# A two-layer hybrid trunk: one weight remainder per norm moved from VectorE to GpSimd, and the order around it changed

### Which function is being tuned?

```python
for i in range(2):
    mod = silu(c) @ ada_w[i] + ada_b[i]
    sh1, sc1, g1, sh2, sc2, g2 = jnp.split(mod[:, None, :], 6, axis=-1)
    h = rms_norm(x, norm_mix[i]) * (1.0 + sc1) + sh1
    y = dilated_attention(h, ...) if i == 0 else hgrn2_mixer(h, ...)
    x = x + g1 * y
    h = rms_norm(x, norm_ffn[i]) * (1.0 + sc2) + sh2
    x = x + g2 * ((silu(h @ w1[i]) * (h @ w3[i])) @ w2[i])
```

### Which lines change?

The remainder of unit `base + 1` is made by GpSimd in one piece, for all three norms, in place of VectorE's four quarters. On VectorE the remainder of `base + 2` is made in one piece after the residual of tile 1, where before one quarter of it lay between the two halves of the tile 0 activation split. ScalarE rounds tile 0 of the activations before it rounds unit `base + 2`, not after. On TensorE the tile 0 transposes of the norms q = 2 and 3 come after both column halves of the first k of the last unit, not after one; the tile 1 transposes come after two of the four k of unit `base + 2`, not after one.

```diff
--- before.py
+++ after.py
@@ -393,8 +393,17 @@
                 pool.dma_start(ada_w[:, n % ADA_RING], a["ada_w"][layer, k * P:(k + 1) * P, b * ADA_COLS:(b + 1) * ADA_COLS]
                                ).then_inc(ada_in[n % ADA_RING], 16)
 
+            def split_second(m):
+
+                pool.wait_ge(s["rounded"], m + 1)
+                pool.tensor_tensor(wlo[:, m % RAW, :], raw[:, m % RAW, :], hi_of(m).bitcast(F32), ALU.subtract
+                                   ).then_inc(s["split_second"], 1)
+
             for n in range(2 * KC, ADA_FFN1):
+                if n == ADA_FFN0 + ADA_RING:
+                    split_second(M_FFN0 + 1)
                 ada_load(n)
+            split_second(M_IN + 1)
 
             def rec_diff(half, level):
 
@@ -419,6 +428,7 @@
                 for level in range(1, LEVELS + 1):
                     rec_diff(half, level)
 
+            split_second(M_FFN1 + 1)
             pool.wait_ge(s["r_q"], 2 * LEVELS)
             pool.wait_ge(s["r_mm"], 2 * PRODUCTS)
             for n in range(ADA_FFN1, 2 * ADA_BLOCKS * KC):
@@ -562,9 +572,9 @@
                         continue
                     if q == 2:
                         pe.wait_ge(s["yres_t"], 4 * (q - 1) + 3)
-                    unit(m + 2, hT_hi, hT_lo, 4, 0, 512, third, True, False, tiles=(0,), ks=(0,))
+                    unit(m + 2, hT_hi, hT_lo, 4, 0, 512, third, True, False, tiles=(0,), ks=(0, 1))
                     norm_t(q, 1)
-                    unit(m + 2, hT_hi, hT_lo, 4, 0, 512, third, False, False, tiles=(0,), ks=(1, 2, 3))
+                    unit(m + 2, hT_hi, hT_lo, 4, 0, 512, third, False, False, tiles=(0,), ks=(2, 3))
 
             pv = [0, 0]
 
@@ -829,9 +839,8 @@
                 if f == 0:
                     for j in last[:-1]:
                         last_unit(j, 1)
-                    last_unit(NF - 1, 1, ks=(0,), cols=(0,))
+                    last_unit(NF - 1, 1, ks=(0,))
                     norm_t(2, 0)
-                    last_unit(NF - 1, 1, ks=(0,), cols=(1,))
                     last_unit(NF - 1, 1, ks=(1,))
                 else:
                     for c in range(2):
@@ -966,9 +975,8 @@
             mixed_tile(3, 0, tile_done="y_first")
             mixed_tile(1, 1)
             mixed_tile(2, 1, high=[("r_ohi", 4)], low=[("r_olo", 4)])
-            mixed_tile(3, 1, ks=(0,), cols=(0,))
+            mixed_tile(3, 1, ks=(0,))
             norm_t(3, 0)
-            mixed_tile(3, 1, ks=(0,), cols=(1,))
             mixed_tile(3, 1, ks=(1,))
             ffn(1, M_FFN1)
 
@@ -1164,8 +1172,8 @@
                 qkv_extra(m)
             def after_tile_0(q, base):
 
+                norm_round(q, 0)
                 round_unit(base + 2)
-                norm_round(q, 0)
                 norm_stats(q, 1)
 
             round_unit(M_OUT0 + 2)
@@ -1355,16 +1363,6 @@
                 nc.vector.tensor_tensor(wlo[:, m % RAW, :], raw[:, m % RAW, :], fp(hi_of(m)), ALU.subtract
                                         ).then_inc(s["split"], 1)
 
-            def split_quarters(m, quarters):
-
-                dve.wait_ge(s["rounded"], m + 1)
-                for c in quarters:
-                    cut = slice(c * 512, (c + 1) * 512)
-                    i = nc.vector.tensor_tensor(wlo[:, m % RAW, cut], raw[:, m % RAW, cut], fp(hi_of(m)[:, cut]),
-                                                ALU.subtract)
-                if quarters[-1] == 3:
-                    i.then_inc(s[split_of(m)[0]], 1)
-
             def ada_op(n):
 
                 blk, k = divmod(n, KC)
@@ -1493,9 +1491,9 @@
                                                 ALU.mult, ALU.add)
                 i.then_inc(s["xn_aff"], 1)
 
-            def norm_rest(q, t, groups=range(2)):
-
-                for g in groups:
+            def norm_rest(q, t):
+
+                for g in range(2):
                     dve.wait_ge(s["xn_hi"], 4 * q + 2 * t + g + 1)
                     v = lambda y: y[:, 4 * g:4 * g + 4, t * P:(t + 1) * P]
                     nc.vector.tensor_tensor(v(hT_lo), v(hT), fp(v(hT_hi)), ALU.subtract).then_inc(s["xn_lo"], 1)
@@ -1503,17 +1501,13 @@
             def boundary(q, base, late_head=False):
 
                 residual(q - 1, base - 1, range(2))
-                split_quarters(base + 1, (0, 1, 2))
                 norm_scale(q, 0)
                 if late_head:
                     att_out(LATE + 3)
                 norm_affine(q, 0)
-                split_quarters(base + 1, (3,))
-                norm_rest(q, 0, (0,))
-                split_quarters(base + 2, (0,))
-                norm_rest(q, 0, (1,))
+                norm_rest(q, 0)
                 residual(q - 1, base - 1, range(2, 4))
-                split_quarters(base + 2, (1, 2, 3))
+                split_unit(base + 2)
                 norm_scale(q, 1)
                 norm_affine(q, 1)
                 norm_rest(q, 1)
```

### Where does the old version spend its time?

How to read it: one execution, slowest core, us unless ns; L and a number is a source line. 1 busy time by engine, 2 the same in 40 slices (tenths; PEclk the granted TensorE clock), 3 DMA queues, 4 the chain that set the end, 5 groups by cost and what they waited for, 6 DMA issues and landing times.

```text
span 861.9 us, 10974 instructions
## 1 busy us (share of the span) xinstructions
PE 835.1 (97%) x4254; PEld 697.2 (81%) x4254; DVE 611.7 (71%) x749; ACT 432.4 (50%) x549; POOL 123.7 (14%) x154
## 2 busy tenths in 40 slices
PE   4999999999999999999999999999999999999998
PEld 2778888878878987888888887888888788887886
DVE  4897798787888776577566685787867756644544
ACT  5365464454535666443344366778575635434431
POOL 3000101111110100011010000467810000000000
PEclk9899999999999999999999999999999999999999
DMA  9997888886977835688788755434254567765521
GB/s 320 366 357 249 284 275 269 281 256 219 281 260 241 263 115 189 190 277 294 253 278 267 248 169 173 147 103 143 98 179 129 182 220 244 243 201 170 191 97 50
DMA packets 122103, 188.98 MB, mean 219 GB/s; under 512 B 5683, under 2 KB 91048, under 8 KB 122052
## 3 DMA queue, kind: packets, MB, share of 16 engines
q1 hardware_dynamic: 109796, 146.10, 52.3%
q0 software_dynamic: 12256, 42.18, 14.6%
HBM read 187.18 MB, written 1.09 MB: 218 GB/s over the span
## 4 chain that ended last, share of the span: by engine, by line
PE 81%; DVE 9%; ACT 5%; issue 3%; DMA 1%; POOL 1%; SPq 0%; DVEq 0%; ACTq 0%; POOLq 0%
PE bank L516 66%; PE bank L632 2%; PE bank L738 2%; PE bank L712 2%; ACT whi L980 2%; DVE wlo L1355 2%; DVE acc L1376 1%; PE bank L907 1%; PE bank L585 1%; PE bank L851 1%; PE bank L693 1%; DMA x<-in_x_dram 1%; PE bank L582 1%; PE bank L721 1%; DVE wlo L1363 1%
## 5 line engine op out<-in xcount | busy, mean ns | idle before, releaser
L1355 DVE TENSOR_TENSOR wlo<-raw,whi 128x2048 fp32r<-128x2048 f32 x120 | 278.5, 2326 | 41.1 <-ACT whi L980 41.0
L980 ACT ACTIVATE whi<-raw 128x2048 fp32r<-128x2048 f32 (+1 forms) x124 | 235.6, 1901 | 22.8 <-DMA raw<-in_attn_w_qkv_dram 13.3
L516 PE MATMUL bank<-whi,hT_hi 128*128 128x512 f32 (+1 forms) x728 | 195.5, 392 | 0.9 <-DVE arena L1593 0.9
L516 PE MATMUL bank<-wlo,hT_hi 128*128 128x512 f32 (+1 forms) x752 | 195.0, 382 | 1.3 <-DVE wlo L1363 1.3
L516 PE MATMUL bank<-whi,hT_lo 128*128 128x512 f32 (+1 forms) x728 | 187.5, 380 | 0.0
L516 PEld LDWEIGHTS bank<-wlo,hT_hi 128*128 128x128 f32 x752 | 138.0, 189 | 30.3 <-DVE wlo L1363 2.5
L516 PEld LDWEIGHTS bank<-whi,hT_lo 128*128 128x128 f32 x728 | 133.2, 188 | 26.5
L516 PEld LDWEIGHTS bank<-whi,hT_hi 128*128 128x128 f32 x728 | 130.0, 189 | 27.4 <-issue 3.4
L393 POOL DMA_DIRECT2D ada_w<-in_ada_w_dram x80 | 42.6, 533 | 513.6 <-DVE acc L1376 496.4
L1376 DVE SCALAR_TENSOR_TENSOR acc<-ada_w,cact,acc 128x1024 f32<-128x1024 f32 x80 | 102.3, 1279 | 7.4 <-DMA ada_w<-in_ada_w_dram 5.1
L1216 ACT ACTIVATE arena<-bank 128x256 f32<-128x256 f32 x44 | 14.5, 381 | 166.9 <-PE bank L516 166.9
(11 more groups left out here) (185 smaller groups left out, 839.5 us busy)
## 6 DMA issues: line engine op xcount, KB each, us to landing
raw<-in_ffn_w_dram SPq DMA_DIRECT2D x88, 512.0 KB, 4.9
ada_w<-in_ada_w_dram POOLq DMA_DIRECT2D x80, 512.0 KB, 4.9
raw<-in_attn_w_qkv_dram SPq DMA_DIRECT2D x62, 512.0 KB, 6.4
raw<-in_ffn_w_dram SPq DMA_DIRECT2D x22, 1024.0 KB, 5.0
raw<-in_hgrn_w_in_dram SPq DMA_DIRECT2D x16, 1024.0 KB, 5.6
arena<-in_ada_w_dram SPq DMA_DIRECT2D x16, 512.0 KB, 10.3
raw<-in_attn_w_qkv_dram SPq DMA_DIRECT2D x4, 1024.0 KB, 7.6
raw<-in_attn_w_out_dram SPq DMA_DIRECT2D x4, 1024.0 KB, 6.7
```

What stands on the lines that cost most here:

```text
L516: mm = nc.tensor.matmul(dst[t][c][:, 0:n], lhs[:, k0 + k, t * P:(t + 1) * P], w[:, k, c * 512:c * 512 + n], start=start and k == 0, stop=s ...
L980: return nc.scalar.activation(dst, src, ACT.Copy)
L1355: nc.vector.tensor_tensor(wlo[:, m % RAW, :], raw[:, m % RAW, :], fp(hi_of(m)), ALU.subtract).then_inc(s["split"], 1)
```

### How fast was the old version?

| what | before |
|---|---|
| median of 3 runs (lowest to highest) | 863.67 us (863.02 to 865.71) |
| the profiled execution's own time, and its span | 863.67 us, 861.9 us |
| TensorE (PE) busy | 835.1 us, 97% |
| VectorE (DVE) busy | 611.7 us, 71% |
| ScalarE (ACT) busy | 432.4 us, 50% |
| GpSimd (POOL) busy | 123.7 us, 14% |
| chain that ended last | PE 81%, DVE 9%, ACT 5%, issue 3%, DMA 1%, POOL 1% |
| PE busy in 310 to 333, 505 to 530, 664 to 684 us | 22.18 of 23, 24.13 of 25, 19.11 of 20 us |
| POOL busy in the same three stretches | 0 us |
| whole split on DVE (L1355, 128 x 2048) | 120 times, mean 2326 ns |
| split in quarters on DVE (L1363, 128 x 512) | 24 times, 0.68 us each |

### Faster or slower?

The edit cost 0.79% of the run time.

The changed kernel takes 871.32 us (median of 4, 869.68 to 872.58) against 863.48 us before (4 runs). The ratio, taken over all 21 runs of the changed kernel (868.93 to 872.96), is 1.0079 with a 95% interval of 1.0063 to 1.0094. The forecast was 865.8 us with a range up to 868.6 us.

A forecast was written before the change was run, and what follows sets the result against it. The prediction took TensorE to bound the kernel, almost without a gap at the norms. It summed 863.67 + 2.1 - 0.1 + 0.3 = 866.0 us, said 865.8 for possible better overlap, range 863.2 to 868.6 us.

The forecast's parts named there:

- VectorE's steps beside it will stretch: I add 0.1 us per norm.: At the three norms: VectorE's steps running beside GpSimd's subtract get longer, 0.1 us per norm, 0.3 us in the sum.
- The change acts only through the wait in front of the tile 1 transposes.: At the norms: TensorE loses 0.8 to 1.2 us each awaiting VectorE's residual, remainder and scaling; only that chain matters.
- 7 to 11 us for a subtract: GpSimd's remainder of unit base+1: 4.2 to 14 us scaled from 512 columns, likely 7 to 11 while VectorE is busy.
- GpSimd has the remainder done in time for TensorE.: GpSimd has 12.4 us from the rounded unit (504.98) to TensorE's first use at 517.39, which should just do.
- The later tile 0 transposes and the whole remainder cost 1.0 to 1.1 us at each of q = 2 and 3; q = 1 gains 0 to 0.2 us.: Tile 0 transposes 0.7 us later at q = 2, 3; split 2.3 us, not 1.89; q = 1 rounds tile 0 earlier.
- The quarters taken off VectorE were hardly on the path.: 2.7 us of quarter splits per norm leave VectorE; three of four lay where it would wait for ScalarE's statistics anyway.
- TensorE only loses the wait.: At the norms: TensorE's loss was counted as waiting and later transposes only, 1.0 to 1.1 us at q = 2 and 3.

### Why was the prediction wrong?

**The main cause.** The forecast was 865.8 us (863.2 to 868.6); the kernel took 871.3 us. While GpSimd subtracts two SBUF tensors (4.6 to 4.9 us), a VectorE add whose two inputs are both in SBUF waits until GpSimd is done. In the changed kernel that caught one add of the residual at each norm: 4.37, 4.65 and 2.44 us instead of 0.69, and each ended 0.55 or 0.56 us behind GpSimd's end. That add stands at the head of the chain residual, statistics, scaling, transposes, and TensorE then waited 2.3 to 2.4 us at the first two norms. With the move alone, in the old order, the kernel took 869.3 us against 863.3; with all changes of order and GpSimd idle, 865.4 us; with GpSimd writing zeros for 4.7 us in the same place but reading nothing, 864.8 us and every add at 0.69 us.

This agrees with the Trainium skill, page SBUF - State Buffer, section "Who interferes with whom": a VectorE instruction with two SBUF inputs contends with a GpSimd instruction that reads SBUF, not with one that only writes. By the same page, section "Summary: rules for kernel authors", the second of the two to issue is blocked until the first finishes. The run with zeros written shows the exception, and the adds that end 0.55 us behind GpSimd show the block.

**Step by step.** What each norm costs is told here by its stretch: the time from the first add of its residual to TensorE's first product with tile 1 of the new activations (19.93, 18.63 and 18.62 us before, 23.11, 22.77 and 19.93 us changed).

- *"VectorE's steps beside it will stretch: I add 0.1 us per norm."* This is the step that failed. It priced the contention as a mild slowdown, 0.3 us in all. It is a hold for as long as GpSimd's instruction still runs, and the move alone made the three stretches 6.3 us longer.
- *The change acts only through the wait in front of the tile 1 transposes.* Wrong with it: the held add lies in the residual of tile 0. TensorE had had no wait in front of the tile 0 transposes of q = 2, and in the changed kernel it waited 2.42 us there; from the first add these transposes came 2.20, 3.26 and 1.03 us later than before.
- The trace of before had shown the hold. In the recurrence, where GpSimd also subtracts, VectorE's split took 3.36 us instead of 2.28 when it met GpSimd, and GpSimd then 3.20 us instead of some 1.1:

```profile
603.29 1.72 POOL L410 TENSOR_TENSOR arena<-acc 128x512 f32<-128x512 f32 x1
603.80 3.36 DVE L1355 TENSOR_TENSOR wlo<-raw,whi 128x2048 fp32r<-128x2048 f32 x1
604.97 3.20 POOL L409 TENSOR_TENSOR arena<-acc,ada_w 128x512 f32<-128x512 f32 x1
608.13 1.15 POOL L410 TENSOR_TENSOR arena<-acc 128x512 f32<-128x512 f32 x1
```

  GpSimd's first one ends at 605.01, and VectorE's ends 2.15 us later, at 607.16, about the 2.28 us that it needs alone; GpSimd's next one ends 1.01 us behind that. These are turns, not sharing, and VectorE gets its turn between two GpSimd instructions that follow each other at once. The prediction took the spread of GpSimd's durations for a range of speeds, and so read 7 to 11 us for a subtract that takes 4.6 to 4.9.
- *GpSimd has the remainder done in time for TensorE.* Right, though by a duration that was too long: it ended at 512.74 us at q = 2, and TensorE's first use of it, at 524.47, came with no wait.
- *The later tile 0 transposes and the whole remainder cost 1.0 to 1.1 us at each of q = 2 and 3; q = 1 gains 0 to 0.2 us.* Right in kind and a little too dear. With the order changed and GpSimd left idle the stretches changed by +0.90, +0.91 and -0.24 us. At q = 2 the tile 0 transposes came 0.68 us later where 0.7 was forecast, and the tile 1 transposes 1.04 us later where 1.3 was.
- *The quarters taken off VectorE were hardly on the path.* Right. With the move alone nothing came back at q = 2 and 3. At q = 1 0.52 us did, but by ScalarE, whose rounding of unit `base + 2` fell into TensorE's wait.
- *TensorE only loses the wait.* The forecast had no term for the clock. Behind a wait of 2.3 us at q = 1 the granted clock was 0.66 in 318 to 323 us, with 0.50 in 319 to 321, which is the lower level of 1.2 GHz, and eight transposes took 1.88 us instead of 1.09. With nine products of the identity put into the wait of q = 1 and 2 the clock stayed at 1.00 and the two stretches were 1.23 and 0.61 us shorter, some 1.8 of the 8.6 us.

The parts, each measured alone, don't simply add. The order alone changes the stretches by -0.24, +0.90 and +0.91 us, the move alone by +1.69, +3.51 and +1.07; together they give 7.8 us, and the changed kernel loses 3.18, 4.14 and 1.31, 8.6 us in all.

- At q = 2 and 3 the changed kernel is 0.27 and 0.67 us below the sum. The later place of the tile 0 transposes (0.68 us with the order alone) costs nothing behind a held add: counted from the first add they start at 8.46 and 6.23 us, with the move alone at 8.44 and 6.24. At q = 2 the lower clock, which cost some 0.7 us in the changed kernel and 0.3 with the move alone, takes part of that back.
- At q = 1 it is 1.73 us above the sum. The clock is 1.23 of it: it fell in the changed kernel and not with the move alone (eight transposes in 1.88 and 1.09 us), and the nine products in the wait gave this much back. The other 0.50 us is a gain that each part has when alone and that can be had only once: ScalarE's rounding out of the way of tile 0, by which the tile 1 residual starts 4.7 us behind the tile 0 transposes and not 5.2.

Why the clock fell behind one wait of 2.3 us and not behind the other stays open.

### What carries over to other kernels?

Before work goes to an idle GpSimd, list what VectorE does at that time: look for instructions with two SBUF inputs, since here such an add stood still until a GpSimd instruction that read SBUF had ended. One such instruction at the head of a chain that TensorE waits for can cost nearly the whole hold, whatever the busy totals say: 3.5 of 4.0 us at q = 2, and 1.7 of 3.7 us at q = 1, where ScalarE was late anyway. If the work has to go there, put it where VectorE waits anyway (q = 3 here, where the move cost 1.1 us and not 3.5). Cutting it into short instructions is worth a trial: with four quarters the kernel was 4.9 us over before and not 7.8, with intervals that overlap and no row of an add beside a quarter.

### What did the runs show of the hardware?

- A VectorE multiply with one PSUM input ran at 0.68 us in the middle of GpSimd's subtract; the add of two SBUF tensors that followed took 4.37 us.
- GpSimd's subtract of 128 x 2048 float32 took 4.6 to 4.9 us, about twice VectorE's 2.28 us. It took 4.59 us where no VectorE instruction with two SBUF inputs was running at its start, and 4.74 and 4.91 us where one still ran for 0.28 and 0.44 us.
- A wait of TensorE of 2.3 us at q = 1 was followed by the lower clock in the changed kernel and not with the move alone (transposes 1.88 and 1.09 us), so a wait of that length may or may not cost the clock. At q = 2 a wait of 2.42 us was followed by it in the changed kernel, and one of 3.09 us with the move alone (granted clock 0.67 and 0.69 in 515 to 520 us).
- The products of the identity that filled TensorE's wait were written as plain float32 matmuls and not as transposes. Each left two records and took 0.23 us (36 records in 4.18 us), where a real transpose leaves one and eight of them take 1.04 to 1.09 us.
